# ScalarE scales the modulation rows of the dense layer, GpSimd only adds them

**Trace summary.** The page is one execution under the profiler, slowest core; times in us unless marked ns, Lnnn a source line. Parts: engine busy times, 40 slices in busy tenths (PEclk is TensorE's granted clock), DMA queues, the critical chain, the costliest instruction groups (busy, mean ns, idle before and its releaser), DMA issues.

```text
span 1434.0 us, 18275 instructions
## 1 busy us (share of the span) xinstructions
PE 1304.2 (91%) x6697; PEld 1093.6 (76%) x6698; DVE 910.2 (63%) x930; ACT 638.5 (45%) x621; POOL 398.6 (28%) x311
## 2 busy tenths in 40 slices
PE   5898996899999999878999979989999999999990
PEld 2567875688888878766787859878989898988970
DVE  4887877645444454446646556568676767789683
ACT  3571323322232212235633256547565656677562
POOL 1100000557888889880000006100000000000003
PEclk9999998899999999999999989999999999999995
DMA  9634534346888956551122058989877777999866
GB/s 339 212 120 156 176 110 147 103 130 210 256 237 268 252 177 179 179 168 59 59 91 86 0 176 267 257 289 348 280 255 259 256 261 256 336 363 370 275 212 194
DMA packets 220380, 300.11 MB, mean 209 GB/s; under 512 B 6492, under 2 KB 178788, under 8 KB 220340
## 3 DMA queue, kind: packets, MB, share of 16 engines
q1 hardware_dynamic: 198768, 222.31, 48.1%
q0 software_dynamic: 21152, 77.14, 17.1%
q10 hardware_dynamic: 420, 0.13, 0.0%
HBM read 272.27 MB, written 27.28 MB: 209 GB/s over the span
## 4 chain that ended last, share of the span: by engine, by line
PE 72%; DVE 7%; issue 6%; POOL 5%; ACT 4%; DMA 4%; SPq 1%; POOLq 0%; DVEq 0%; ACTq 0%
PE banks L1775 17%; PE banks L1777 17%; PE banks L1776 17%; PE banks L2119 10%; PE banks L2121 4%; POOL mod_buf L555 2%; DMA e_raw<-in_exp_w 2%; PE banks L2142 2%; PE banks L2143 2%; DVE w_lo L1112 1%; ACT e_hi L966 1%; SPq L456 1%; POOL mod_buf L556 1%; DMA mod_first<-in_mix_mod_w 1%; DVE e_lo L1534 1%
## 5 line engine op out<-in xcount | busy, mean ns | idle before, releaser
L1534 DVE TENSOR_TENSOR e_lo<-e_raw,e_hi 128x3072 fp32r<-128x3072 f32 (+1 forms) x99 | 305.8, 3095 | 77.7 <-ACT e_hi L966 77.3
L1775 PE MATMUL banks<-h_hi,w_hi 128*128 128x512 f32 x672 | 273.3, 407 | 24.4 <-DVE h_lo L1235 16.5
L1776 PE MATMUL banks<-h_lo,w_hi 128*128 128x512 f32 x672 | 268.0, 399 | 0.0
L1777 PE MATMUL banks<-h_hi,w_lo 128*128 128x512 f32 x672 | 267.6, 398 | 0.0
L966 ACT ACTIVATE e_hi<-e_raw 128x3072 fp32r<-128x3072 f32 (+1 forms) x99 | 251.9, 2560 | 32.6 <-PE banks L2143 16.7
L1112 DVE TENSOR_TENSOR w_lo<-raw,w_hi 128x2048 fp32r<-128x2048 f32 (+1 forms) x66 | 181.8, 2755 | 114.7 <-ACT w_hi L721 113.0
L2119 PE MATMUL banks<-ht,e_hi 128*128 128x320 f32 x880 | 226.6, 345 | 2.7 <-DVE ht L1736 1.3
L2121 PE MATMUL banks<-ht,e_lo 128*128 128x160 f32 x880 | 207.5, 236 | 0.0
L721 ACT ACTIVATE w_hi<-raw 128x2048 fp32r<-128x2048 f32 (+1 forms) x66 | 117.4, 1778 | 159.8 <-PE banks L1777 159.7
L1775 PEld LDWEIGHTS banks<-h_hi,w_hi 128*128 128x128 f32 x672 | 130.2, 194 | 56.0 <-issue 10.4
L2121 PEld LDWEIGHTS banks<-ht,e_lo 128*128 128x128 f32 x880 | 167.9, 191 | 0.9 <-issue 0.8
(11 more groups left out here) (279 smaller groups left out, 2112.2 us busy)
## 6 DMA issues: line engine op xcount, KB each, us to landing
e_raw<-in_exp_w SPq DMA_DIRECT2D x68, 1536.0 KB, 8.1
mod_buf<-in_ffn_mod_w POOLq DMA_DIRECT2D x32, 768.0 KB, 5.5
raw<-in_dense_w SPq DMA_DIRECT2D x44, 512.0 KB, 5.4
raw<-in_w_in SPq DMA_DIRECT2D x20, 1024.0 KB, 5.2
e_raw<-in_exp_w SPq DMA_DIRECT2D x16, 1280.0 KB, 6.5
e_raw<-in_exp_w SPq DMA_DIRECT2D x16, 1024.0 KB, 7.9
mod_buf<-in_mix_mod_w POOLq DMA_DIRECT2D x20, 768.0 KB, 7.7
raw<-in_dense_w SPq DMA_DIRECT2D x16, 704.0 KB, 4.7
```

What stands on the lines that cost most here:

```text
L1534: nc.vector.tensor_tensor(e_lo[:, j % RAWS, 0:E_SIZE[j]], e_raw[:, j % RAWS, 0:E_SIZE[j]], e_hi[:, j % HIS, 0:E_SIZE[j]].bitcast(F32), ALU ...
L1775: nc.tensor.matmul(ps, hi, x_hi, start=start, stop=False)
L1776: nc.tensor.matmul(ps, hi, x_lo, start=False, stop=False)
L1777: return nc.tensor.matmul(ps, lo, x_hi, start=False, stop=stop)
```

**Timings so far.**

| what | value |
|---|---|
| median of three runs | 1436.75 us |
| the profiled execution's own time | 1435.57 us |
| its span | 1434.0 us |
| PE busy | 1304.2 us (91%) |
| DVE busy | 910.2 us (63%) |
| ACT (ScalarE) busy | 638.5 us (45%) |
| POOL (GpSimd) busy | 398.6 us (28%) |
| mean granted TensorE clock | 0.959 |

**Computes.**

```python
def adaln(c, w_mod, b_mod):
    m = jax.nn.silu(c) @ w_mod + b_mod
    shift, scale, gate = jnp.split(m, 3, axis=-1)
    return shift[:, None, :], scale[:, None, :], gate[:, None, :]

def swiglu(h, w1, w3, w2):
    return (jax.nn.silu(h @ w1) * (h @ w3)) @ w2

shift, scale, gate = adaln(c, ffn_mod_w[0], ffn_mod_b[0])
h = rms_norm(x, ffn_norm[0]) * (1.0 + scale) + shift
x = x + gate * swiglu(h, dense_w1[0], dense_w3[0], dense_w2[0])   # 1024 -> 2816 -> 1024, 512 tokens
```

**Modification.** GpSimd's two multiplies of a group are gone, and with them its wait for the load. ScalarE waits for the load instead and scales the eight rows of 384 columns, one activation each, at a place after every even up unit's `hidden`, and in `down` between the splits and the square. GpSimd waits for four (then eight) of these activations. TensorE waits for five steps of GpSimd a group in place of seven.

```diff
@@ GpSimd, mod_group
-                    pool.wait_ge(mod_part, own * 7 + steps[0])
+                    pool.wait_ge(mod_part, own * 5 + steps[0])
                 for h in range(2):
                     part = mod_buf[:, h]
-                    scalars = silu_c[:, KH * h:KH * h + KH].unsqueeze(2).to_broadcast([P, KH, MC])
-                    pool.wait_ge(mod_loaded[h], q * 16 + 16)
-                    step(nc.gpsimd.tensor_tensor(part, part, scalars, ALU.mult))
+
+                    pool.wait_ge(mod_scaled, own * K + (KH * h + KH))
                     step(nc.gpsimd.tensor_tensor(part[:, 0:2], part[:, 0:2], part[:, 2:4], ALU.add))
@@ ScalarE
+            def mod_products(q):
+
+                for h in range(2):
+                    act.wait_ge(mod_loaded[h], q * 16 + 16)
+                    for k in range(KH):
+                        nc.scalar.activation(mod_buf[:, h, k], mod_buf[:, h, k], ACT.Copy,
+                                             scale=silu_c[:, KH * h + k:KH * h + k + 1]).then_inc(mod_scaled, 1)
@@
             with act.Fori(0, UP_LOOPS) as g:
                 for i in range(SLOTS):
                     hidden(g * SLOTS + (UP_HEAD + i), 2 * (i % 2), U_UP + UP_HEAD + i + 2, (g, 32))
+                    if i % 2 == 0:
+                        mod_products(g * 2 + (MIX_DVE + i // 2))
             for n in range(UP_TAIL, UP_U):
                 hidden(n, 2 * (n % 2), U_UP + n + 2, None)
+                if n % 2 == 0:
+                    mod_products(MIX_DVE + 2 * UP_LOOPS + (n - UP_TAIL) // 2)
             def down(m, ahead, loops):
                 for u in ahead:
                     split(u, loops)
+                mod_products(m + (MIX_DVE + 2 * UP_LOOPS + 2))
                 square(m + K, m)
@@ TensorE, mod_turn
-                pe.wait_ge(mod_part, (q - MIX_DVE) * 7 + 7)
+                pe.wait_ge(mod_part, (q - MIX_DVE) * 5 + 5)
```

More of the change, by code:

```diff
@@ L303, in trunk_kernel @@
         mod_half = sem("mod_half")
+        mod_scaled = sem("mod_scaled")
         first_turned = sem("first_turned")
```

**Predicted.** PE was taken to bound up, with GpSimd's group already as long as a block in down. Terms: down 82 + 3, up 40, clock 16 + 6, sum 147, so 1584 us, range 1550 to 1608.

**Outcome.** Slower: a run takes 9.7% more time than it did.

The changed kernel took 1576.18 us (median of four runs, 1575.19 to 1576.93) against 1436.56 us of the kernel before, measured again beside it: 1.0969 times as long, 95% interval 1.0950 to 1.0988, or 140 us more. Its profiled execution has a span of 1573.5 us, where the kernel before had 1434.0.

A forecast was written before the change was run, and what follows sets the result against it.

The forecast's parts named there:

- Neither engine is overloaded: Both stages: GpSimd left about 9.5 us a group, ScalarE given about 4.5 us; the products' place in ScalarE's order decides.
- Down, 13.7 us a block: Down turn: PE waits for split 1.4, products 2.4, GpSimd's halves and steps; less today's 2 us, seven blocks, +82.
- Less the 2 us that each block waits: Down: PE already waits about 2 us a block before its turn, taken off the 13.7 us in seven blocks.
- the eighth wait: Down, last block: its split is released half a block earlier, so only +3 us.
- Up, ten waits of 4 us: Up: GpSimd ends near 419.1, PE ends the odd unit at 415.1; 4 us, ten times, +40.
- Clock: 2.3 us behind each long wait: After long waits matmuls resume at clock 0.50 for some 5 us: +16 us, and perhaps +6 in up.
- a way to the other side: Down: products run before each block's last matmul, GpSimd's group shrinks below 15.6 us, eight waits go: 1423 us; faster 0.03.

**Why the prediction was right.**

It forecast 1584 us (1550 to 1608) and 1576.18 was measured. The mechanism was the forecast one, but single terms were mis-sized in both directions, and that the sum came within 8 us is in part luck: 12 us too little for the clock and 12 us of gain that were not in it cancel.

The main cause is the place of the products in ScalarE's order. In the down projection they stand behind a split that the block's last matmul releases, and TensorE wants the finished sums right after that matmul; so it waits 12.0 to 12.9 us in seven blocks and 4.2 in the eighth. In the up projection they come 3.3 us behind the even unit, and TensorE waits 3.3 to 3.8 us at nine turns and 2.0 at the tenth. Together that is 123.8 us of waits at the turns, where the kernel before had 6.5. With the down products put ahead of both splits and the up products one unit earlier, and nothing else altered, the kernel took 0.9956 of the time before (1424.2 us against 1431.5 on the same chip). With the products left on GpSimd, and only its start tied to ScalarE's order near that place, it took 1.1679 times as long.

Point by point:

- *Neither engine is overloaded, the place of the products in ScalarE's order decides.* Right, as those two runs show.
- *Down, 13.7 us a block from the last matmul to the turn.* Measured 12.0. Every link was a little shorter: four products 2.1 us (2.4 said), GpSimd's first half with the next load's issue 4.4 (5.0), its second half 4.0 (4.4), the last two mostly because the addition of 768 columns took 1.80 us and not 2.2.
- *Less the 2 us that each block waits in the kernel before.* This step failed. Its trace has waits in the last four down blocks only, 6.5 us in all. In the first four GpSimd was still ahead, by a lead from up, where TensorE turns only every 22.1 us: its last addition ended 8 us before the first down turn, then 5, 3 and 0.3 us before the next three, and the blocks followed every 15.3 us. The 8.2 us of "issue" idle that stand beside the 6.5 in the profile are no second wait; they are the same four pauses seen by the weight loads (2.8, 2.0, 1.7 and 1.6 us). Taking off 14 us where 6.5 were there nearly offset the 1.7 us too many in each link sum, by luck: 82.9 us of added down waits were measured, 85 forecast (the eighth wait was 4.2 us and not 3).
- *Up, ten waits of 4 us.* Measured 34.4 us against 40, for the same shorter additions.
- *Clock: 2.3 us behind each long wait, 16 us; perhaps 6 in up.* Down was nearly right: 2.6 us behind each of the seven long pauses, 18 us. Up was mis-sized: from its first turn to its tenth a period has a mean of 27.44 us, against 22.13 before and with a mean wait of 3.45, which leaves 1.9 us of slow restart each, 17 us in nine. A pause of 3.6 us is long enough. Windows of the changed kernel, around the up turn at 441.4 us (columns: stretch, PE, PEld, DVE, ACT, POOL busy, granted clock, DMA share, GB/s):

```profile
437.60:441.20 3.60, 0.19 (x1) 0.00 (x0) 1.76 (x3) 2.43 (x2) 3.44 (x3) 0.97 0.92 254
441.20:443.20 2.00, 1.81 (x6) 1.54 (x7) 2.00 (x1) 0.00 (x0) 1.30 (x3) 0.50 1.05 283
443.20:445.20 2.00, 2.00 (x7) 1.58 (x7) 0.68 (x2) 0.00 (x0) 2.00 (x4) 0.69 1.13 252
445.20:447.20 2.00, 2.00 (x11) 1.62 (x10) 0.00 (x0) 0.00 (x0) 0.05 (x1) 1.00 0.97 381
```

- *Not in the sum at all: about 12 us of gain.* Before, at the start of up, a DVE subtraction fell together with a GpSimd multiply, and then TensorE waited 3.23 us for `w_lo` and resumed at half the clock. GpSimd's multiply, DVE's two subtractions and TensorE's wait in the timelines before:

```profile
272.33 2.76 POOL L555 TENSOR_TENSOR mod_buf<-mod_buf,silu_c 128x1536 f32<-128x1536 f32 x1
...
272.38 3.27 DVE L1489 TENSOR_TENSOR act_lo<-tmp_b,act_hi 128x512 fp32r<-128x512 f32 x1 [0.70 <-ACT act_hi L906]
275.57 3.90 DVE L1112 TENSOR_TENSOR w_lo<-raw,w_hi 128x2048 fp32r<-128x2048 f32 x1
...
279.62 0.79 PE L1775 MATMUL banks<-h_hi,w_hi 128*128 128x512 f32 x1 [3.23 <-DVE w_lo L1112]
```

and DVE after:

```profile
272.45 0.69 DVE L1502 TENSOR_TENSOR act_lo<-tmp_b,act_hi 128x512 fp32r<-128x512 f32 x1 [0.70 <-ACT act_hi L914]
274.26 2.29 DVE L1125 TENSOR_TENSOR w_lo<-raw,w_hi 128x2048 fp32r<-128x2048 f32 x1 [1.11 <-ACT w_hi L721]
```

That put the end of the fourth up unit 5.6 us ahead (298.79 against 304.43). The tie itself does this, as GpSimd now starts its first group only at 293.56: with the multiplies left on GpSimd and only its start tied, the fourth unit also ended at 299.3. Another 1.8 us of wait for DVE at the first down block went, and 4.6 us behind the dense layer. The cause of these 4.6 us stays open; they may be no effect of the change, as the runs of the kernel before alone spread over 6 us on one chip (1429.6 to 1435.74).

The account closes: waits 123.8 - 6.5 = 117.3; slow restarts 34 (17 in up, 18 in down, 2 behind the last up turn, less 3 that the kernel before has in the down stretch); 12 gained. That is 139 us, where the span grew by 139.5.

The prediction also named a way to the other side, products that run before the last matmul of each block, at 1423 us. That is what the kernel with both placements moved forward does. Its 1424.2 us look like a hit and are not: they were taken on a chip where the kernel before took 1431.5 us, so 7 us were gained and not the 14 that the prediction took for waits in all eight blocks.

**What to carry to other kernels.**

When work moves to another engine, find out what stands ahead of it in that engine's order and what releases that, before the busy times are compared: here the same products cost 140 us or nothing. A consumer that used to run ahead on its own loads loses that freedom when it is tied to an engine paced by the main pipeline. A pause of TensorE of some 3.5 us cost 1.9 us of slow restart and one of 12 us cost 2.6, so count pauses and not only their sum. Of the pauses under 2.5 us here some cost as much and others next to nothing.

**What the runs showed of the hardware.**

- The slow restart after a TensorE pause grew little with the pause: a mean of 1.9 us behind some 3.5 us of idling (1.5 to 2.9 each), 2.5 behind 6.0, 2.6 behind 12.2.
- Short pauses did not all lower the clock. In the kernel before, the matmuls behind a wait of 2.13 us (from 505.98) soon ran at 0.50, and those behind one of 2.40 us (from 586.70) at 1.00; behind a wait of 2.12 us in the kernel with the products moved forward in both stages the clock stayed at 1.00 too. Windows of the kernel before, behind its two pauses:

```profile
508.00:510.00 2.00, 2.00 (x6) 1.60 (x5) 2.00 (x1) 0.00 (x0) 1.92 (x2) 0.50 0.85 340
...
587.00:589.00 2.00, 2.00 (x12) 1.65 (x11) 1.72 (x2) 0.08 (x1) 1.72 (x2) 1.00 0.98 230
```

- DVE's subtraction of 2048 columns had a mean of 3.62 us in the up projection before and 2.33 after, without GpSimd's multiplies, and 3.63 in the kernel that keeps the multiplies and only ties their start. One of 512 columns took 3.27 us beside a multiply that had begun 0.05 us earlier, and 0.69 us alone. The Trainium skill, "SBUF — State Buffer", section "SBUF: two separate sides", says that a GpSimd operation that reads SBUF and a DVE operation with two SBUF inputs lock one port pair against each other for a whole instruction; this pair of traces agrees (2.76 us of multiply and then 0.5).
- An activation of 128x384 with a per-partition scale took 600 ns, and eight of them in a row 4.14 us. The Trainium skill, "ScalarE: Activation LUTs", section "What ACT_TABLE_LOAD costs", gives 186 ns + 0.833 ns a column + 93 ns for a pointer operand, an estimate of 599 ns here, with about 93 ns of overlap between neighbours; the trace agrees.
